# Layer and RMS norms with tile sums on GpSimd and products of constants, and a reordered mixer, in a one-core transformer kernel

**Trace summary.** The page is one execution under the profiler, slowest core; times in us unless marked ns, Lnnn a source line. Parts: engine busy times, 40 slices in busy tenths (PEclk is TensorE's granted clock), DMA queues, the critical chain, the costliest instruction groups (busy, mean ns, idle before and its releaser), DMA issues.

```text
span 2596.4 us, 35453 instructions
## 1 busy us (share of the span) xinstructions
PE 2361.9 (91%) x15008; PEld 2111.9 (81%) x15008; DVE 1738.4 (67%) x2301; ACT 1308.5 (50%) x1620; POOL 85.7 (3%) x94
## 2 busy tenths in 40 slices
PE   6789989759999999999996898899999897799999
PEld 6689988558887887888885787688998786688999
DVE  5555443448889888888885557656774557655773
ACT  4554443437677777777774533344444433244442
POOL 0200000300000000000000001000000001000000
PEclk9899998869999999999998888799999889899999
DMA  7235443018999999999993321044445321043544
GB/s 251 81 115 194 159 152 129 17 66 325 351 340 347 352 341 347 350 345 344 362 348 122 114 82 33 5 135 138 178 158 183 98 82 49 1 130 130 179 154 139
DMA packets 162373, 482.16 MB, mean 186 GB/s; under 512 B 8992, under 2 KB 102304, under 8 KB 130976
## 3 DMA queue, kind: packets, MB, share of 16 engines
q1 hardware_dynamic: 162208, 479.83, 52.1%
HBM read 478.75 MB, written 1.05 MB: 185 GB/s over the span
## 4 chain that ended last, share of the span: by engine, by line
PE 80%; DVE 11%; ACT 5%; issue 1%; POOL 1%; SPq 1%; DMA 0%; DVEq 0%; ACTq 0%; POOLq 0%
PE pb L458 79%; ACT wH L1222 2%; DVE ringL L1779 2%; PE pb L466 2%; DVE W L1788 2%; DVE TM L1794 1%; DVE rX L1788 1%; DVE sq L1779 1%; ACT L1219 1%; DVE rX L1779 1%; DVE W L1779 1%; DVE W L2517 0%; DVE nL L1779 0%; DVE sm L1920 0%; ACT rX L1219 0%
## 5 line engine op out<-in xcount | busy, mean ns | idle before, releaser
L1779 DVE TENSOR_TENSOR ringL<-ring,wH 128x2048 fp32r<-128x2048 f32 (+1 forms) x467 | 1036.8, 2222 | 459.1 <-ACT wH L1222 458.9
L1222 ACT ACTIVATE wH<-ring 128x2048 fp32r<-128x2048 f32 (+1 forms) x467 | 866.2, 1857 | 498.3 <-PE pb L458 472.4
L458 PE MATMUL pb<-nH,wH 128*128 128x272 f32 (+1 forms) x2056 | 617.2, 300 | 34.9 <-DVE nL L1779 34.9
L458 PE MATMUL pb<-nH,ringL 128*128 128x272 f32 (+1 forms) x2056 | 602.7, 293 | 0.0
L458 PE MATMUL pb<-nL,wH 128*128 128x272 f32 (+1 forms) x2056 | 601.9, 293 | 0.0
L458 PEld LDWEIGHTS pb<-nH,wH 128*128 128x128 f32 x2056 | 403.3, 196 | 46.1 <-issue 43.3
L458 PEld LDWEIGHTS pb<-nL,wH 128*128 128x128 f32 x2056 | 403.5, 196 | 1.1
L458 PEld LDWEIGHTS pb<-nH,ringL 128*128 128x128 f32 x2056 | 403.4, 196 | 0.0
L458 PE MATMUL pb<-wH,xgH 128*128 128x512 f32 x704 | 284.6, 404 | 4.7 <-DVE ringL L1779 4.7
L458 PE MATMUL pb<-wH,xgL 128*128 128x512 f32 x704 | 280.7, 399 | 0.0
L458 PE MATMUL pb<-ringL,xgH 128*128 128x512 f32 x704 | 278.2, 395 | 0.0
(11 more groups left out here) (251 smaller groups left out, 3252.6 us busy)
## 6 DMA issues: line engine op xcount, KB each, us to landing
ring<-w_exp_in SPq DMA_DIRECT2D x176, 1024.0 KB, 4.9
ring<-w_exp_out SPq DMA_DIRECT2D x88, 1024.0 KB, 5.0
ring<-w_up SPq DMA_DIRECT2D x44, 1024.0 KB, 4.8
ring<-w_in SPq DMA_DIRECT2D x28, 1024.0 KB, 5.1
ring<-w_ffn_in SPq DMA_DIRECT2D x22, 1024.0 KB, 4.8
ring<-w_down SPq DMA_DIRECT2D x32, 704.0 KB, 4.1
ring<-w_out SPq DMA_DIRECT2D x16, 1024.0 KB, 5.2
ring<-w_gate SPq DMA_DIRECT2D x16, 1024.0 KB, 5.4
```

The costliest lines, as they stand in the source:

```text
L458: return pe.e.matmul(out, lhsT, rhs, start=start, stop=stop, **kw)
L1222: return act.e.activation(out, x, ACT.Copy, **kw)
L1779: return dve.e.tensor_tensor(out, x, y, op)
```

**Starting point.**

- median of 3 runs: 2603.61 us (2602.77 to 2608.31)
- profiled execution, its own time: 2598.19 us
- its span in the trace: 2596.4 us
- mean granted TensorE clock: 0.939
- busy: TensorE (PE) matmuls: 2361.9 us, 91%
- busy: weight loads (PEld): 2111.9 us, 81%
- busy: VectorE (DVE): 1738.4 us, 67%
- busy: ScalarE (ACT): 1308.5 us, 50%
- busy: GpSimd (POOL): 85.7 us, 3%

**Computes.**

```python
    # first block, per layer
        mix = jnp.concatenate([self_out, cross_out], axis=-1) @ w_out[i]
        x = layer_norm(DN_ALPHA * x + mix, ln_attn_g[i], ln_attn_b[i])
        if i % 2 == 0:
            ffn = swiglu(x, w_ffn_in[j], w_ffn_out[j])
        else:
            ffn = moe_swiglu(x, w_router[j], b_router[j], w_exp_in[j], w_exp_out[j])
        x = layer_norm(DN_ALPHA * x + ffn, ln_ffn_g[i], ln_ffn_b[i])
    # second block, per layer
        n = rms_norm(h, norm_mix[l])
        h = h + hybrid_mixer(n, w_in[l], ...).astype(h.dtype)
        n = rms_norm(h, norm_ffn[l])
        h = h + conv_gated_mlp(n, w_up[l], conv_ffn[l], w_down[l]).astype(h.dtype)

def hybrid_mixer(n, ...):
    proj = n @ w_in
    o_a = gated_deltanet(aq, ak, av, az, aa, ab, ...)   # triangular inverse and values per chunk, then a state from chunk to chunk
    o_b = dsa_attention(bq, bk, bv, iq, ik, iw, ...)    # index scores, top k, attention
    gates = jax.nn.sigmoid(n @ w_gate + b_gate).reshape(Bsz, T, 2, D)
    y = gates[:, :, 0] * (o_a @ w_branch_a) + gates[:, :, 1] * (o_b @ w_branch_b)
    return y @ w_out
```

**Patch.** In each norm GpSimd adds the first seven tiles (of the residual for the mean of a layer norm, of the squares for an RMS norm) as they come, and TensorE takes this sum and the eighth tile. Variances and mean squares are made as columns, with one value per partition and two or three columns; root and reciprocal act on these; a diagonal matrix and a matrix of ones spread the result over the partitions again, in PSUM. The squares of RMS norms 1 to 3 are taken as their tiles come. Between these steps TensorE makes products of constants that nobody reads (`keep_awake`). The first two chunks of the stage behind a norm, and of a few other stages, are multiplied tile by tile of the input, so that each product needs one high and one low part at a time.

In the mixer the three chunks of the delta rule are strands of their own and stand ahead of the projections in the order of turns; keys are projected and normed ahead of queries; the index is made ahead of the attention's queries; both tiles of the top-k go through its rounds together.

```diff
+            def four_products(keys, x, t0, t1, steps, name, ends, high, low):
+                (ca, ha, la), (cb, hb, lb) = take(KT, 256), take(KT, 256)
+                banks = [PB.take(pe, name(key), ends(key)) for key in keys]
+                for k in range(KT):
+                    pe.wait_ge(*high(k))
+                    for i, bank in enumerate(banks):
+                        h, l, c_ = (ha, hb)[i // 2], (la, lb)[i // 2], slice(128 * (i % 2), 128 * (i % 2) + 128)
+                        mm(bank[:, 0:t1 - t0], h[:, k, c_], x[0][:, k, t0:t1], k == 0, False)
+                        mm(bank[:, 0:t1 - t0], l[:, k, c_], x[0][:, k, t0:t1], False, False)
+                    pe.wait_ge(*low(k))
+                    for i, bank in enumerate(banks):
+                        h, c_ = (ha, hb)[i // 2], slice(128 * (i % 2), 128 * (i % 2) + 128)
+                        ins = mm(bank[:, 0:t1 - t0], h[:, k, c_], x[1][:, k, t0:t1], False, k == KT - 1)
+                        if k == KT - 1:
+                            if i % 2:
+                                c = (ca, cb)[i // 2]
+                                ins.then_inc(*w_used.up(c))
+                                steps.same(name(keys[i]), w_used.at(c))
+                            else:
+                                ins.then_inc(*steps.up(name(keys[i])))
...
+            def keep_awake(name, n):
+                for _ in range(n):
+                    mm(PB.of(("awake", name))[:, 0:128], C("ident"), C("ones"), True, True)
+            def mean_of(li, last):
+                PB.take(pe, ("awake", ("ln", li)), keep=True)
                 bank = PB.take(pe, ("mu", li), (ln.dve, ("centered", li, 7)))
-                for k in range(KT):
-                    pe.wait_ge(*res(k))
-                    ins = mm(bank[:, 0:S], C("mean"), r3[:, k, NM:T2], k == 0, k == KT - 1)
-                ins.then_inc(*ln.pe.up(("mu", li)))
+                pe.wait_ge(*ln.pool.at(("sum", li)))
+                mm(bank[:, 0:S], C("mean"), tile_sum[:, 0:S], True, False)
+                pe.wait_ge(*last)
+                mm(bank[:, 0:S], C("mean"), r3[:, KT - 1, NM:T2], False, True).then_inc(*ln.pe.up(("mu", li)))
+                keep_awake(("ln", li), 4)
+            def column_stats(bank, x, spans, first, last):
+                for i, (t0, t1) in enumerate(spans):
+                    ins = mm(bank[:, i:i + 1], x[:, t0:t1], C("mean", 0, 1), first and i == 0,
+                             last and i == len(spans) - 1, skip_group_check=True)
+                return ins
+            def spread_roots(bank, n):
+                for c in range(0, n, 128):
+                    ins = mm(bank[:, c:min(c + 128, n)], C("ones"), spread_diag[:, c:min(c + 128, n)], c == 0,
+                             c + 128 >= n, skip_group_check=True)
+                return ins
+            def layer_norm(li):
                 bank = PB.take(pe, ("var", li), (ln.act, ("sd", li)))
                 for k in range(KT):
                     pe.wait_ge(*ln.act.at(("square", li, k)))
-                    ins = mm(bank[:, 0:S], C("mean"), q3[:, k, NM:T2], k == 0, k == KT - 1)
+                    ins = column_stats(bank, q3[:, k, :], [A_, B_], k == 0, k == KT - 1)
+                    if k < KT - 1:
+                        keep_awake(("ln", li), 1)
                 ins.then_inc(*ln.pe.up(("var", li)))
-            def ffn_in(f, steps, x_low, t0, t1):
+                keep_awake(("ln", li), 4)
+                bank = PB.take(pe, ("rstd", li), (ln.dve, ("scaled", li, 7)))
+                pe.wait_ge(*ln.dve.at(("diag", li)))
+                spread_roots(bank, S).then_inc(*ln.pe.up(("rstd", li)))
+                keep_awake(("ln", li), 6)
+                PB.give(("awake", ("ln", li)))
...
+            def first_unit(f, steps, bk, x_high, x_low, t0, t1):
+                n = t1 - t0
+                for z in range(2):
+                    c, h, l = take(4, 512)
+                    for k in range(4):
+                        kk = 4 * z + k
+                        pe.wait_ge(*x_high(kk))
+                        for i, bank in enumerate(bk):
+                            c_ = slice(128 * i, 128 * i + 128)
+                            mm(bank[:, 0:n], h[:, k, c_], nH[:, kk, t0:t1], kk == 0, False)
+                            mm(bank[:, 0:n], l[:, k, c_], nH[:, kk, t0:t1], False, False)
+                        pe.wait_ge(*x_low(kk))
+                        for i, bank in enumerate(bk):
+                            ins = mm(bank[:, 0:n], h[:, k, 128 * i:128 * i + 128], nL[:, kk, t0:t1], False, kk == KT - 1)
+                            if k == 3 and i == 3:
+                                ins.then_inc(*w_used.up(c))
+                                steps.pe.same(("in", f, 0, 3), w_used.at(c))
+                            elif kk == KT - 1:
+                                ins.then_inc(*steps.pe.up(("in", f, 0, i)))
...
-            def rms_norm(ri, h_ready):
+            def mean_square(ri):
+                PB.take(pe, ("awake", ("rms", ri)), keep=True)
                 bank = PB.take(pe, ("ms", ri), (rms.act, ("sd", ri)))
-                for k in range(KT):
-                    pe.wait_ge(*rms.act.at(("square", ri, k)))
-                    ins = mm(bank[:, 0:T2], C("mean"), q3[:, k, :], k == 0, k == KT - 1)
-                ins.then_inc(*rms.pe.up(("ms", ri)))
+                pe.wait_ge(*rms.pool.at(("sum", ri)))
+                column_stats(bank, tile_sum, stat_tiles, True, False)
+                keep_awake(("rms", ri), 3)
+                pe.wait_ge(*rms.act.at(("square", ri, KT - 1)))
+                column_stats(bank, q3[:, KT - 1, :], stat_tiles, False, True).then_inc(*rms.pe.up(("ms", ri)))
+                keep_awake(("rms", ri), 5)
+            def rms_norm(ri):
+                bank = PB.take(pe, ("rms", ri), (rms.dve, ("scaled", ri, 7)))
+                pe.wait_ge(*rms.dve.at(("diag", ri)))
+                spread_roots(bank, T2).then_inc(*rms.pe.up(("rms", ri)))
+                keep_awake(("rms", ri), 4)
+                PB.give(("awake", ("rms", ri)))
...
-                    for c in range(6):
+                    for c, part in ((2, 0), (3, "k"), (0, 0), (1, "q"), (4, 0), (5, "v")):
                         yield from pair(c, "conv", pj.dve)
-                        if c in (3, 5):
+                        if part:
                             yield
-                            done.add(("conv", c))
+                            done.add(("conv", part))
                     yield from pair(0, "kik", pj.act)
                     for c in range(2):
+                        yield from pair(c, "iq", pj.act)
+                    done.add("iq")
+                    for c in range(2):
                         yield from pair(c, "qb", pj.act)
-                    for c in range(2):
-                        yield from pair(c, "iq", pj.act)
-                    done.add("attention")
+                    done.add("qb")
                     for c in range(2):
                         yield from pair(c, "zz", pj.act)
+                    yield
                     yield from until(("o", 2))
...
-                weave([projections(), delta_a(), delta_b(), attention()])
+                weave([delta(0), delta(1), delta(2), norms(), queries(), attention(), projections()])
...
-            def rms_norm(ri, h_ready):
-                f(sm[:, 504:505], C("eps6"), ACT.Sqrt)
-                for k in range(KT):
-                    act.wait_ge(*h_ready(k))
-                    if ri % 2 == 0 and k == 0:
+            def square(ri, k, ready):
+                if k == 0:
+                    f(sm[:, 504:505], C("eps6"), ACT.Sqrt)
+                    if ri == 0:
                         act.wait_ge(*ln.pe.at(("var", 3)))
-                    f(q3[:, k, :], hX[:, k, :], ACT.Square).then_inc(*rms.act.up(("square", ri, k)))
+                act.wait_ge(*ready)
+                f(q3[:, k, :], hX[:, k, :], ACT.Square).then_inc(*rms.act.up(("square", ri, k)))
+            def rms_norm(ri):
                 act.wait_ge(*rms.pe.at(("ms", ri)))
-                f(sd, PB.of(("ms", ri))[:, 0:T2], ACT.Sqrt, bias=C("eps6")).then_inc(*rms.act.up(("sd", ri)))
+                f(root3, PB.of(("ms", ri))[:, 0:3], ACT.Sqrt, bias=C("eps6")).then_inc(*rms.act.up(("sd", ri)))
                 for k in range(KT):
                     act.wait_ge(*rms.dve.at(("scaled", ri, k)))
...
+            def diagonals(n):
+                return tt(spread_diag[:, 0:128 * n].rearrange("p (t k) -> p t k", t=n),
+                          C("ident").unsqueeze(1).to_broadcast([128, n, 128]),
+                          root3[:, 0:n].unsqueeze(2).to_broadcast([128, n, 128]), ALU.mult)
             def layer_norm(li, split=True):
                 dve.wait_ge(*ln.pe.at(("mu", li)))
                 mu = PB.of(("mu", li))[:, 0:S]
                 for k in range(KT):
```

(90 more changed lines are left out.)

647 lines of the change are left out of this document (337 added, 310 removed).

**After the run.** Change in run time: -0.4%.

The changed kernel takes 2588.57 us (median of 6 runs, 2585.77 to 2595.88) against 2603.19 us for the kernel before (6 runs, 2595.98 to 2608.31). By these medians it is 14.6 us faster, where 77 were forecast. The ratio is 0.996, with a 95% interval of 0.9941 to 0.9978, which is 6 to 15 us. The time lies above the range of 2475 to 2575 us. With the runs added later the median of the kernel before became 2600.27 and then 2599.86 us; the ratios are estimates of their own and not quotients of these medians. A trace is of one execution.

What follows compares the result with a forecast made beforehand. The prediction held that where the change acts TensorE isn't full and the chain runs through VectorE and ScalarE. Its terms, 43 + 15 - 5 + 24 = 77 us, gave 2527 us, range 2475 to 2575 us.

Steps and rivals of the forecast that it cites:

- the norms' part: At the norms: 43 us from shorter chains, earlier squares and tile-by-tile products, plus 15 us from a higher clock.
- The deduction for GpSimd's sums: Behind the layer norm with no stage between, GpSimd's sums, with unread products ahead of real ones, cost 5 us.
- The unread products: Around the norms, unread products and shorter gaps raise the clock: 2 us per norm, put at 15 us.
- The root on columns: In each norm's chain, root and reciprocal on two or three columns save 1.5 us, eight times, 12 us.
- Early squares: Three RMS norms no longer begin their squares after the last tile: about 3 us each, 9 us.
- The wait of 10.5 us for ScalarE: TensorE's single wait for the last layer norm's output, placed ahead of the first RMS norm's squares: 10.5 us.
- The wait for low parts: After the norms TensorE waits 43.9 us in eight waits; tile-by-tile products take off half, 22 us.
- The mixer: Three chunks at once and a merged top-k fill time without matmuls: 12 us per layer, 24 us, least certain.
- the slower case: New strand order starves TensorE early, exposes VectorE's attention: 40 us lost per mixer against 55 won, about 2628 us; slower 0.05.

**Why the prediction was wrong.**

**The sign was right, the size was not.** 77 us were forecast and 14.6 came. With the mixer's part alone the kernel took 2587.26 us (ratio to before 0.9959, 0.9946 to 0.9973), with the norms' part alone 2604.15 us (1.0007, 0.999 to 1.0024). So the main cause of the measured gain is the new mixer. The main cause of the shortfall is the norms' part, which held 58 of the 82 us of forecast gains before a deduction of 5, and brought none: each operation taken off a norm's chain was counted as time saved, and what was put in its place (GpSimd's additions, sums in columns, products that nobody reads) took the time back.

**The deduction for GpSimd's sums was the step that failed most.** The prediction had seen that GpSimd's sum of the tiles is exposed behind a norm with no stage between, but put 5 us on it together with the unread products. GpSimd's addition takes 0.72 to 0.76 us a tile; VectorE's addition of the same shape, `rX<-rX,pb`, with one input in PSUM, takes 0.415 us and ScalarE's square 0.416 us. Where tiles come at that pace, the last of six additions ends 3.2 and 3.5 us behind them. The Trainium skill's page "GPSIMD Engine Reference", section "Elementwise — side-by-side cycle accounting", gives a two-input addition on GpSimd 1.96 times VectorE's time at 2,048 elements; the trace agrees in kind, with 1.74 times (721 to 415 ns) at 256. With five of the six additions left out at the fourth layer norm and all RMS norms (their values are then wrong) the kernel took 2566.44 us, 22 us less. In the four stretches between stages where these norms stand, the traces give 24.1 us less: 12.9 us less standstill of TensorE, and 11.2 us less for nearly the same matmuls, with 16.4 us at the half clock (1.2 GHz) instead of 45.3. Behind the experts TensorE stands still for 4.5 us and the granted clock falls from 1.00 to 0.50 meanwhile; behind the first mixer it stands still for 2.2 us and the clock falls 0.3 us after it starts again. The column sums of one tile took 0.8 us at the third RMS norm, where the wait was 1.0 us and the clock stayed at 1.00, and 1.2 us at the second. The 22 us are no gain that was there to take: with TensorE adding all eight tiles of these norms itself the kernel took 2588.97 us, as the changed one.

**The unread products, put at 15 us together with shorter gaps, gave none.** They do hold the clock: behind the second layer norm the real products ran at 1.00 from the start with them, at 0.50 for about 6 us without. The Trainium skill's page "TensorE: Matmul & The Clock Gate", section "What's actually happening", says that "the default state is throttled, and activity releases the throttle"; the two runs agree. But TensorE takes its queue in order: a group of unread products stands between every two sums of the variance, so that with them the variance ended 3.0 us after the last square at full clock and 4.9 us at half clock, instead of 1.4 before. Without any unread product the kernel took 2589.92 us (0.9956), the same as with them: about 3 us back in the gaps, 6 us given away in the feed-forward stages behind them, in one trace each.

**The root on columns did not save 1.5 us per norm.** The reciprocal did fall from 1.8 to 0.17 us and the root from 0.48 to 0.26 us. The diagonal (0.42 us), the matmuls that spread it and the unread products ahead of those took the time back. From the end of the sum to the first scaled tile it went from 2.3 to 1.8 us at the first layer norm, from 2.3 to 2.8 at the second, and from 2.4 to 3.5 at the first RMS norm. Nor is a sum in columns cheaper for TensorE, which the prediction did not count at all: 32 records of one column took 3.7 us at full clock and 7.0 us at the half clock, where 16 records of 256 columns had taken 3.7 us at full clock.

**Early squares rested on a wrong premise.** 9 us were forecast since three RMS norms would no longer begin their squares behind the last tile. But the kernel before already began them 2.6 us ahead of the end of the stage's last product behind both mixers, and 0.7 us ahead of it at the third RMS norm; behind the mixers the last square followed its tile at once. The changed kernel's gaps there are 10.6 and 10.8 us, where 10.0 and 10.0 stood before.

**A wait was misread, and half of it taken for a gain.** Low parts are what rounding leaves of the activations; a third of a stage's matmuls needs them. The wait for them was 43.9 us, and 22 of these were to go, as waits behind the norms. Only 32.9 us, in five waits, stand behind norms; two waits of 5.1 us each lie late in the mixers and are still there. The wait of 10.5 us for ScalarE was taken for one ahead of the first RMS norm; it stands at the router behind the third layer norm:

```profile
548.44 6.96 PE L458 MATMUL pb<-small_w,hX 128*128 128x8 f32 x32 [10.52 <-ACT hX L1219]
```

Behind the experts TensorE waited 7.3 us for the squares and then 11.0 us for the low part of the mixer's weights, which VectorE makes, in 2.3 us, behind all low parts of the activations; the changed kernel does the same, and TensorE waited 7.1 us there. The wait for low parts fell by 27.7 us, more than forecast, but the unread products turned part of it into busy time, and the gap at the first layer norm went only from 13.8 to 12.3 us. At the second layer norm and its projections 5.7 us were gained, with the unread products and without; that it was the tile-by-tile products is not shown by a run of its own. The third RMS norm's gap shrank by 6.4 us, but together with the mixer behind it the norms' part alone took 356.1 us against 355.5 before.

**The mixer was forecast to give 24 us and gave 12.6 to 16,** by the kernel's time with the mixer's part alone against two medians of the kernel before. In the traces 8.0 us are in the first mixer and only 1.8 in the second, where 12 each were forecast. The place was right in the first: the part with few products, at clocks of 0.66 to 0.79, was filled. But the time at the half clock shrank there (96.4 to 65.5 us) and not the idle time. The attention's chain still sets the end. Its input came later, its top-k ran in 23 us instead of 51, and its units began 6 us later than before. Putting the projections first in the order of turns took another 11 us (2577.44 us). That this comes by an earlier index is not shown, since the top-k moved by only 3 to 5 us.

Two small slips in sums changed nothing: eight norms at 2 us are 16 and not 15, and the slower case should set 53 us won, not 55, against 80 lost.

**What to carry to other kernels.**

Before handing a sum to a slower engine (here GpSimd), compare its time per tile with the pace at which the tiles come at that very place; where they come in a burst the sum is on the path, and TensorE can pay once for the wait and again for the clock that it loses. Look up where each wait of a total stands before a change is said to end it. Count it as a gain only if the end of the next stage moves, not if the wait's name disappears or the first product starts sooner: filler work hides a gap without closing it, and in an in-order queue it delays what comes behind. Time the halves of a large change apart, since one of them can carry all of it: here the mixer's half alone took 2587.26 us, the whole 2588.57.

**What the runs showed of the hardware.**

A standstill of TensorE of 4.5 us ahead of the fourth layer norm came with a clock of 0.60 over 1377 to 1382 us, where it had been 1.00; with the same matmuls behind a pause of 1.2 us it stayed at 1.00 for the whole norm. Matmuls of a single column are not cheap in f32: a 128x1 record took 352 ns at the half clock beside a weight load of 333 ns. With TensorE summing all eight tiles in columns, the 48 of them at the first RMS norm took 9.8 us, where sixteen records with 272 columns took the kernel before 6.0 us in the same place; the clock was at 0.50 for nearly all of the first and for 4.1 us of the second. And two kernels of the same time (2588.57 us with the unread products and 2589.92 us without) had 294.5 and 332.9 us at the half clock in their traces: the share of low clock by itself doesn't tell which is faster.
